# Picking the first experts' rows with the slot matrix as the stationary operand, for two experts instead of one

**Profiler page.** The page is one execution under the profiler, slowest core; times in us unless marked ns, Lnnn a source line. Parts: engine busy times, 40 slices in busy tenths (PEclk is TensorE's granted clock), DMA queues, the critical chain, the costliest instruction groups (busy, mean ns, idle before and its releaser), DMA issues.

```text
span 1024.1 us, 27156 instructions
## 1 busy us (share of the span) xinstructions
PE 885.5 (86%) x12106; PEld 667.0 (65%) x12106; DVE 411.8 (40%) x645; ACT 194.3 (19%) x389; POOL 324.7 (32%) x351
## 2 busy tenths in 40 slices
PE   4699977766959999999999577998799999999982
PEld 2599944446946767777777344696566777777762
DVE  1479979652273232122122652134623211211345
ACT  1454157341111001000010032122100100100101
POOL 3347824210015233433552112001324334344131
PEclk9899989967967999999999878998599999999996
DMA  9994649992177999999999798013689999999951
GB/s 358 323 353 141 231 147 376 405 381 115 42 295 275 400 415 414 417 416 413 416 408 411 290 308 317 1 42 155 261 326 410 413 412 418 415 413 416 414 193 62
DMA packets 82968, 317.89 MB, mean 310 GB/s; under 512 B 16203, under 2 KB 35039, under 8 KB 58192
## 3 DMA queue, kind: packets, MB, share of 16 engines
q1 hardware_dynamic: 59840, 272.12, 67.3%
q0 software_dynamic: 17408, 41.00, 11.0%
q10 hardware_dynamic: 5648, 3.75, 1.2%
HBM read 306.14 MB, written 22.71 MB: 321 GB/s over the span
## 4 chain that ended last, share of the span: by engine, by line
PE 71%; DMA 12%; DVE 8%; ACT 4%; issue 4%; POOL 1%; ACTq 1%; SPq 0%; DVEq 0%; POOLq 0%
PE ps L686 70%; DMA raw<-in_w_mod 2%; DMA wrow<-wcd 2%; DMA raw<-in_w_in_even 1%; DMA raw<-in_w_out_even 1%; DMA raw<-in_w_fnet 1%; DMA xg<-ysl,die 1%; DMA ysl<-yrow,stab 1%; DMA par<-modd 1%; DVE y L1828 1%; ACTq L1179 1%; PE ps L744 1%; DVE share L1806 1%; DMA h<-ysl,die 0%; DVE tmp L1598 0%
## 5 line engine op out<-in xcount | busy, mean ns | idle before, releaser
L686 PE MATMUL ps<-wring,xT 128*32 128x256 f32 x6144 | 342.6, 383 | 7.8 <-DVE xT L1781 3.3
L686 PEld LDWEIGHTS ps<-wring,xT 128*32 128x32 f32 x6144 | 239.4, 111 | 105.0 <-issue 8.2
L686 PE MATMUL ps<-wring,hT 128*32 128x256 f32 x3072 | 172.5, 379 | 1.9 <-issue 1.9
L640 POOL DMA_INDIRECT ysl<-yrow,stab x84 | 83.8, 998 | 257.8 <-ACT yrow L1355 240.4
L686 PEld LDWEIGHTS ps<-wring,hT 128*32 128x32 f32 x3072 | 120.8, 110 | 47.3 <-issue 2.8
L1788 DVE TENSOR_TENSOR hid<-ps,sg 128x384 f32<-128x384 f32 x32 | 17.7, 555 | 289.1 <-ACT sg L1349 289.1
L632 POOL DMA_INDIRECT xg<-xs,stab x90 | 91.8, 1020 | 35.4 <-issue 26.2
L686 PE MATMUL ps<-H,hTh 128*128 128x256 f32 x336 | 100.3, 299 | 0.0
L686 PE MATMUL ps<-H,hTl 128*128 128x256 f32 x336 | 98.2, 292 | 0.0
L686 PE MATMUL ps<-L,hTh 128*128 128x256 f32 x336 | 98.2, 292 | 0.0
L686 PE MATMUL ps<-raw,cS 128*32 128x256 f32 x768 | 55.4, 432 | 28.0 <-DMA raw<-in_w_mod 27.9
(11 more groups left out here) (268 smaller groups left out, 906.0 us busy)
## 6 DMA issues: line engine op xcount, KB each, us to landing
wring<-in_w_gate_exp SPq DMA_DIRECT2D x64, 1024.0 KB, 12.5
wring<-in_w_up_exp SPq DMA_DIRECT2D x64, 1024.0 KB, 13.8
wring<-in_w_down_exp SPq DMA_DIRECT2D x64, 1024.0 KB, 16.9
raw<-in_w_mod SPq DMA_DIRECT2D x48, 1024.0 KB, 10.2
raw<-in_w_in_even SPq DMA_DIRECT2D x10, 1024.0 KB, 21.6
par<-modd POOLq DMA_DIRECT2D x10, 1024.0 KB, 12.5
raw<-in_w_out_even SPq DMA_DIRECT2D x4, 1024.0 KB, 13.0
raw<-in_w_fnet SPq DMA_DIRECT2D x4, 1024.0 KB, 13.0
```

The costliest lines, as they stand in the source:

```text
L640: pool.indirect_dma_start(out=ysl4, out_offset=bass.IndirectOffsetOnAxis(ap=stab[:, 16 * s + e:16 * s + e + 1], axis=0), in_=yrow3[:, s, : ...
L686: return nc.tensor.matmul(out, a, b, start=start, stop=stop)
```

**Starting point.**

| of the profiled execution | value |
|---|---|
| its own time / its span | 1025.93 us / 1024.1 us |
| PE busy (share of the span) | 885.5 us (86%) |
| DVE busy | 411.8 us (40%) |
| ACT busy | 194.3 us (19%) |
| POOL busy | 324.7 us (32%) |
| PE line 686 on the chain that ended last | 70% of the span |
| matmuls `ps<-wring,xT`, 192 per expert | x6144, 342.6 us |
| matmuls `ps<-wring,hT`, 96 per expert | x3072, 172.5 us |
| matmuls `ps<-oh,h`, 48 per layer | x96, 442/445/553 ns (min/median/max) |
| stream transposes `xT<-xg` | x30, 1596 ns mean |
| DMA, mean | 310 GB/s |

**Computes.**

```python
def hier_moe(h, ...):
    ...
    expert_id = g_idx * EXPERTS_PER_GROUP + e_idx
    combine = jnp.sum(jax.nn.one_hot(expert_id, N_EXPERTS, dtype=jnp.float32) * weights[..., None], axis=1)
    hid = jax.nn.silu(jnp.einsum('nd,edf->nef', x, w_gate)) * jnp.einsum('nd,edf->nef', x, w_up)
    hid = hid * combine[:, :, None].astype(hid.dtype)
    return jnp.einsum('nef,efd->nd', hid, w_down).reshape(B, L, D)
```

**Patch.** The 0/1 matrix is made for experts 0 and 1, it becomes the stationary operand (32 slots on each of four column groups), and the tokens become the moving one (256 columns). The product has slots on partitions, four column groups side by side, as a gathered block has; VectorE transposes it by blocks straight from the accumulators into `xT`. VectorE does this for expert 0 after the table for the scatter (`di`), for expert 1 after the tables for the gathers. Expert 1 is no longer gathered, and ScalarE's copy goes.

```diff
-        oh = place("oh", 288, f32, [3, CAP], over=o_s + 12288)
+        oh = place("oh", 576, f32, [2, 3, CAP], over=o_s + 12288)
...
+        picked = [ps[:, b:b + 2, :].rearrange("p b (s n) -> p (b s) n", n=256)[:, 0:GROUPS, :] for b in (0, 5)]
...
-                pool.wait_ge(s_xtp, l + 1)
-                gather(1)
+                pool.wait_ge(s_xtp, 2 * l + 2)
                 gather(2)
+                gather(3)
                 for e in range(1, NE - LATE + 1):
-                    if e + 2 < NE:
+                    if 1 < e < NE - 2:
                         pool.wait_ge(s_xT, NE * l + e + 1)
                         gather(e + 2)
...
-                def x_picked():
-
-                    pe.wait_ge(s_oh, l + 1)
+                def x_picked(e):
+
+
+                    pe.wait_ge(s_oh, 2 * l + e + 1)
                     pe.wait_ge(s_h, 6 * l + 6)
-                    v = [h[:, t, :].rearrange("p (c k) -> p k c", k=8) for t in range(TB)]
-                    for k in range(8):
+                    for s in range(GROUPS):
                         for t in range(TB):
-                            last = mm(ps[:, k // 4, 128 * (k % 4):128 * (k % 4) + CAP], v[t][:, k, :], oh[:, t, :], t == 0, t == 2)
+                            for j in range(4):
+                                last = mm(picked[e][32 * j:32 * j + 32, s, :], oh[:, e, t, 32 * s:32 * s + 32],
+                                          h[:, t, 256 * j:256 * j + 256], t == 0, t == 2)
                     last.then_inc(s_xtp, 1)
...
-                x_picked()
+                x_picked(0)
+                x_picked(1)
                 expert(0)
                 expert(1)
...
-                act.wait_ge(s_xtp, l + 1)
-                for b in range(2):
-                    last = nc.scalar.activation(
-                        xT[:, 0, :, 128 * b:128 * b + 128].rearrange("p s (k n) -> p k s n", k=4),
-                        ps[:, b, :].rearrange("p (k n) -> p k n", k=4)[:, :, 0:CAP].rearrange("p k (s n) -> p k s n", s=GROUPS), ACT.Copy)
-                last.then_inc(s_xT, 1)
                 expert(0)
...
-            V.tensor_tensor(oh[:], iota[:, 0:CAP].unsqueeze(1).to_broadcast([128, 3, CAP]), rank.to_broadcast([128, 3, CAP]),
-                            ALU.is_equal).then_inc(s_oh, 1)
+            for e in range(2):
+                V.tensor_tensor(oh[:, e, :, :], iota[:, 0:CAP].unsqueeze(1).to_broadcast([128, 3, CAP]),
+                                rank[:, :, e:e + 1].to_broadcast([128, 3, CAP]), ALU.is_equal).then_inc(s_oh, 1)
+
+            def picked_transposed(e):
+
+                dve.wait_ge(s_xtp, 2 * l + e + 1)
+                V.transpose(xT[:, e, :, :].rearrange("p s (k n) -> p s k n", k=8),
+                            picked[e].rearrange("p s (n k) -> p s k n", k=8)).then_inc(s_xT, 1)
...
             V.tensor_copy(di[:, 0:6], df).then_inc(s_route, 1)
+            picked_transposed(0)
...
             dve.wait_ge(s_mx, l + 1)
+            picked_transposed(1)
...
-                    dve.wait_ge(s_xg[e % 2], count(48 * ((NE // 2 - 1 + e % 2) * l + (e + 1) // 2), i, 24))
+                    dve.wait_ge(s_xg[e % 2], count(48 * ((NE // 2 - 1) * l + e // 2), i, 24))
...
                 def expert(e, i=None):
-                    if e + 1 < NE:
+                    if 0 < e < NE - 1:
                         x_transposed(e + 1, i)
                     hidden(e, i)
```

More of the change, by code:

```diff
@@ L1451, in route @@
             dve.wait_ge(s_cum, l + 1)
-            cnt, c01, tot, rank = v(512, 16), rt[:, 416:432], rt[:, 432:448], rt[:, 568:571].unsqueeze(2)
+            cnt, c01, tot, rank = v(512, 16), rt[:, 416:432], rt[:, 432:448], rt[:, 568:574].rearrange("p (t e) -> p t e", t=3)
             link(V.tensor_copy(cnt, ps[:, 7, 48:96].rearrange("p (t w) -> p t w", t=3)))
@@ L1458, in route @@
             link(V.tensor_tensor(pos[:, 2, :], pos[:, 2, :], c01, ALU.add))
-            link(V.scalar_tensor_tensor(out=rank, in0=pos[:, :, 0:1], scalar=1.0, in1=sel[:, :, 0:1], op0=ALU.add, op1=ALU.mult))
+            link(V.scalar_tensor_tensor(out=rank, in0=pos[:, :, 0:2], scalar=1.0, in1=sel[:, :, 0:2], op0=ALU.add, op1=ALU.mult))
             col = wcol[:, 0, 0:12].rearrange("p (q t) -> p t q", q=4)
```

**Forecast.** TensorE alone was taken to set the pace; expert 0 starts about 5.2 us earlier but ends only 2.9 us sooner per layer, together 5.8 us, giving 1020.5 us, range 1015.5 to 1024.5.

**After the run.** Run time went down by 1.1%.

The changed kernel took 1015.75 us (median of 4 runs, 1014.44 to 1017.88) against 1027.09 us before (4 runs, 1025.13 to 1030.88): the ratio is 0.9887, 95% interval 0.9853 to 0.9921. The profiled execution took 1015.4 us, with a span of 1013.6 us against 1024.1.

The account below looks back on a forecast made before the run.

Parts of the forecast that it names:

- That TensorE's chain from the 0/1 matrix through the pick to expert 0 sets the pace: Where the change acts, waits run from `oh` through pick, ScalarE's copy and expert 0, which starts 12.76 us after the pick began.
- That the clock rises 17 us after TensorE takes up work, whatever it does: Clock still rises 17 us after the pick began, at 318.52; expert 0 ends 2.9 us sooner per layer.
- the prediction's cases: Clock rises 17 us after the pick began (1020.5 us), 17 us after expert 0's start (1028.2), or 4.3 us after it (1015.8).
- Its most favourable one: Clock rises 4.3 us after expert 0's start, as before; all 10.4 us stay and the kernel takes 1015.8 us.
- That one pick takes 3.9 us at half clock, and both 7.7: New picks: 36 matmuls per expert, four in 0.43 us at half clock; 3.9 us for one, 7.7 us for both.
- the prediction's own price of 5.5 us for 103: Expert 0's other 103 matmuls, after 89 at half clock, take 5.5 us once the clock has risen.
- That the transposition out of the accumulators is hidden: Transposing expert 0's rows on VectorE takes 1.65 us and fits beside the second pick.
- That the first half of the matrix comes 0.2 us sooner: Ahead of the pick, the first half of `oh` comes some 0.2 us sooner.
- That dropping expert 1's gather gives nothing: Expert 1's rows are ready either way; its 1.26 us gap is the hand-over of expert 0's hidden values, so no gain.

**Why the prediction was right in direction and wrong in size.**

**The measured outcome and its main cause.** The kernel took 1015.75 us against 1027.09 (ratio 0.9887, interval 0.9853 to 0.9921), that is 11.3 us less; 1020.5 us was predicted, with 1015.5 to 1024.5 as the range. The median lies 0.25 us inside the range's lower end, and the gain is twice the forecast one (5.7 us, reckoned from 1026.24). Expert 1 starts 21.4 us after the pick's start instead of 26.7 and 26.8 us, in both layers: 10.7 us in all. Three things make it up, and two are gains of time on TensorE: the new picks with their transposition need 9.6 us until expert 0 may start, where the old pick and ScalarE's copy needed 12.8 (3.2 us); and the clock, which the old pick leaves at 0.50, is at 1.00 from 3.6 us into the new picks on, so that expert 0 takes 10.5 us instead of 12.7 (2.1 us). The third keeps both: expert 1's rows are picked as well. With the pick of expert 1 taken out and its gather put back, expert 0 ended still earlier, but TensorE waited 12.5 us for the gathered rows, and the kernel took 1034.22 us, 0.78% more than before.

**That TensorE's chain from the 0/1 matrix through the pick to expert 0 sets the pace.** Right, and right in both layers: what was gained there is what the spans differ by (10.7 and 10.5 us).

**That the clock rises 17 us after TensorE takes up work, whatever it does.** This step failed, and it is the main one. The prediction kept the rise at 17 us after the pick's start, as in the kernel before. It was 17 us there only because 11.8 of it was the old pick. In the changed kernel the clock rose 3.6 us (layer 0) and 3.7 us (layer 1) after the pick began; before, it rose 4.3 and 4.6 us after the start of expert 0's matmuls. The old pick fails to bring it up, and it loses it too: when discarded matmuls had brought it to 1.00 before that pick, it fell to 0.50 4.4 us into it and expert 0 took 13.2 us. None of the prediction's cases had the clock rise during the picks. Its most favourable one (the clock rises 4.3 us after expert 0's start, all 10.4 us stay, 1015.8 us) names nearly the measured time, but by luck: it adds 7.7 us of picks and 12.7 of expert 0, where 9.6 and 10.5 were measured. The trace of the kernel before could have told that 17 us from a restart is no constant. At 240.04 us TensorE restarts after 7.28 us of idle time, busy without a break:

```profile
240.04 7.01 PE L686 MATMUL ps<-wr,mc 128*128 128x20 f32 x32 [7.28 <-DVE wr L1590]
```

There the clock rose at 250.3 us, 10.3 us after the restart and 3.4 us after matmuls of 256 moving columns had followed those of 20.

**That one pick takes 3.9 us at half clock, and both 7.7.** Mis-sized by a factor of two. Each float32 matmul of the source leaves two records: the old pick has 24 in the source and x48 in the profile, an expert's first product 96 and x192. The price of four records in 0.43 us was taken, but for 36 matmuls of the source in place of 72 records. At half clock both picks would have taken 15.4 us (144 records of 107 ns). They took 9.6 because the clock rose during them. With the clock up before they began, they took 8.0 us. Had the clock risen 17 us after the restart, as forecast, correctly counted picks would have ended 15.4 us after their start and expert 0 some 26.5 us after it (1.6 us at half clock, then 177 records of 53.4 ns, the prediction's own price of 5.5 us for 103), against 25.4 us before, and by this estimate the change would have lost about 1 us a layer: the two errors pulled in opposite directions.

**That the transposition out of the accumulators is hidden.** Right: it ends at 307.52 and the second pick at 310.18. It took 0.98 us, not 1.65; that cost or gave nothing.

**That the first half of the matrix comes 0.2 us sooner.** Wrong and harmless: TensorE started 0.51 us after VectorE began it, before and after.

**That dropping expert 1's gather gives nothing.** Right for the kernel before, where expert 1's rows were ready at 323.65 and it started at 328.18 after the usual hand-over of 1.26 us; wrong for the changed one. The slack of 4.5 us was smaller than the 5.3 us by which expert 1 moves forward, and it would not have stayed: when expert 0 runs earlier, the next weight loads go out while the rows are being scattered. In the kernel with expert 1 gathered, the gather began 20.4 us after the pick's start instead of 15.6. The rows also took longer from the first gather to their transposition, 7.6 us instead of 4.9. The same showed when the old pick alone was made faster, by a contiguous stationary operand: expert 0 ended as early as in the changed kernel, and expert 1 then waited 8.4 us in layer 0 and 5.7 in layer 1.

**What the change's form is worth over the plain alternative.** Picking both experts with the old roles, 192 columns moving, also brought the clock up in time (3.5 and 6.1 us into it), but its pick took 12.6 to 13.2 us plus 1.1 us for the copies, and the kernel took 1025.09 us (ratio 0.9985, interval 0.9966 to 1.0004). Its records, with the strided tokens as the stationary operand, start 240 ns apart even at clock 1.00. Until expert 0's start that is 13.7 and 14.3 us, against 9.6 with the new roles.

**What stays open.** Why the clock falls under one pick and rises under another was not isolated: the runs tell which of these picks did which, not the property that decides, and one and the same pick can differ by 2.6 us between the two layers (3.5 and 6.1 us). And that the weight loads delay the scatter is read from the order of their issue, not tested by moving them.

**What to carry to other kernels.**

Before pricing work behind an idle stretch of TensorE, find in the trace after which kind of matmul the clock rose, and compare all restarts of TensorE before taking the time since one for a constant (here 17 us at one, 10 us at another). Count records by the profile's own xN where the price comes from the profile. A stationary float32 operand read with a stride did not get faster with the clock (312 ns at least for 128 columns here, against 192 ns for neighbouring ones), so put the strided view elsewhere, here into VectorE's transposition. When a stage on the path is shortened, ask which transfer had its slack there: both kernels that freed expert 0 without also freeing expert 1 of its gather gave everything back (expert 1 ended later after the pick's start than before, in both layers).

**What the runs showed of the hardware that was not expected.**

- A pick of 48 records, 128 strided stationary and 96 moving columns each, takes 11.8 us at clock 0.50 and 11.77 us when it begins at 1.00, and the clock falls to 0.50 under it although TensorE is busy for 2.00 of every 2.00 us. The Trainium skill, page "TensorE: Matmul & The Clock Gate", section "Part 1: The HAM clock gate", describes the clock as set by how busy TensorE has been; the trace agrees in that the clock moved with what TensorE did, but full busy time in the profile did not hold it up here.
- Records of that pick start 240 ns apart at clock 0.50 and at 1.00. With 128 neighbouring stationary columns, everything else the same, they start 213 ns apart at 0.50 and 111 ns at 1.00.
- The same 32x32-block transposition of 128x768 float32 took 0.98 us out of the accumulators and 1.6 us out of SBUF (medians 982 and 1608 ns), with the same strided view.
